# The beginning of a transformer-like layer on one core: loads, evictions and scoring reordered, and zero matmuls put into waits of TensorE

**Profiler page.** How to read it: one execution, slowest core, us unless ns; L and a number is a source line. 1 busy time by engine, 2 the same in 40 slices (tenths; PEclk the granted TensorE clock), 3 DMA queues, 4 the chain that set the end, 5 groups by cost and what they waited for, 6 DMA issues and landing times.

```text
span 2084.3 us, 37530 instructions
## 1 busy us (share of the span) xinstructions
PE 2056.9 (99%) x14050; PEld 2043.8 (98%) x14050; DVE 1096.9 (53%) x1609; ACT 835.5 (40%) x1173; POOL 72.1 (3%) x95
## 2 busy tenths in 40 slices
PE   8999999999999999999999999999999999999997
PEld 7899999999999999999999999999999999999997
DVE  5675767677766444334555544444444333344454
ACT  5543344544446433343444333333333323233343
POOL 1300000000002000000000000000000000000000
PEclk9999999999999999999999999999999999999999
DMA  6345545545544555554345545445444444444443
GB/s 187 100 142 152 162 143 151 152 143 145 152 144 125 151 151 151 155 156 141 128 154 161 155 148 160 144 139 161 150 139 154 156 146 151 151 140 142 151 131 111
DMA packets 299245, 306.18 MB, mean 147 GB/s; under 512 B 12192, under 2 KB 294904, under 8 KB 299201
## 3 DMA queue, kind: packets, MB, share of 16 engines
q1 hardware_dynamic: 295552, 295.34, 46.9%
q0 software_dynamic: 3616, 10.24, 1.6%
q10 hardware_dynamic: 32, 0.01, 0.0%
HBM read 297.36 MB, written 8.19 MB: 147 GB/s over the span
## 4 chain that ended last, share of the span: by engine, by line
PE 97%; DVE 1%; DMA 1%; ACT 0%; issue 0%; SPq 0%; DVEq 0%; ACTq 0%
PE M L526 26%; PE M L527 26%; PE M L528 26%; PE T L527 5%; PE T L528 5%; PE T L526 5%; DMA x_tok<-in_x_prompt 1%; PE T L719 0%; DVE w_lo L1253 0%; PE T L693 0%; PE S L686 0%; PE S L682 0%; DVE c_all L1580 0%; PE S L850 0%; PE S L586 0%
## 5 line engine op out<-in xcount | busy, mean ns | idle before, releaser
L1253 DVE TENSOR_TENSOR w_lo<-w_raw,w_hi 128x1024 fp32r<-128x1024 f32 (+1 forms) x556 | 670.9, 1221 | 582.9 <-ACT w_hi L892 569.1
L892 ACT ACTIVATE w_hi<-w_raw 128x1024 fp32r<-128x1024 f32 (+1 forms) x556 | 574.2, 1051 | 558.8 <-PE M L528 375.4
L526 PE MATMUL M<-h_hi,w_hi 128*128 128x320 f32 x1792 | 562.0, 314 | 0.5 <-DVE w_lo L1253 0.4
L528 PE MATMUL M<-h_hi,w_lo 128*128 128x320 f32 x1792 | 554.0, 309 | 0.0
L527 PE MATMUL M<-h_lo,w_hi 128*128 128x320 f32 x1792 | 553.9, 309 | 0.0
L526 PE MATMUL M<-o_hi,w_hi 128*128 128x320 f32 x1664 | 513.7, 309 | 0.0
L528 PE MATMUL M<-o_hi,w_lo 128*128 128x320 f32 x1664 | 513.4, 309 | 0.0
L527 PE MATMUL M<-o_lo,w_hi 128*128 128x320 f32 x1664 | 513.4, 309 | 0.0
L526 PEld LDWEIGHTS M<-h_hi,w_hi 128*128 128x128 f32 x1792 | 336.7, 188 | 2.8 <-issue 1.8
L527 PEld LDWEIGHTS M<-h_lo,w_hi 128*128 128x128 f32 x1792 | 336.7, 188 | 0.5
L528 PEld LDWEIGHTS M<-h_hi,w_lo 128*128 128x128 f32 x1792 | 336.4, 188 | 0.0
(11 more groups left out here) (320 smaller groups left out, 1351.7 us busy)
## 6 DMA issues: line engine op xcount, KB each, us to landing
w_raw<-in_w_in SPq DMA_DIRECT2D x208, 512.0 KB, 3.8
w_raw<-in_w_gate SPq DMA_DIRECT2D x88, 512.0 KB, 4.6
w_raw<-in_w_up SPq DMA_DIRECT2D x88, 512.0 KB, 4.5
w_raw<-in_w_down SPq DMA_DIRECT2D x88, 512.0 KB, 3.4
w_raw<-in_w_attn_out SPq DMA_DIRECT2D x32, 512.0 KB, 4.7
w_raw<-in_w_out SPq DMA_DIRECT2D x32, 512.0 KB, 3.5
w_raw<-in_w_conv_out SPq DMA_DIRECT2D x16, 512.0 KB, 3.5
x_tok<-in_x_prompt SPq DMA_DIRECT2D x4, 512.0 KB, 10.6
```

Source lines behind the costliest of these rows:

```text
L526: mm(out, w_hi[:, s, wc:wc + m], x_hi, start=start, stop=False)
L528: done = mm(out, w_lo[:, s, wc:wc + m], x_hi, start=False, stop=stop)
L892: act_fn(w_hi[:, s, 0:n], w_raw[:, s, 0:n], ACT.Copy).then_inc(hi_ready, 1)
L1253: v.tensor_tensor(w_lo[:, s, 0:n], w_raw[:, s, 0:n], w_hi[:, s, 0:n].bitcast(f32), ALU.subtract)\
```

**Starting point.**

| what | before |
|---|---|
| median of 3 runs | 2086.9 us (2085.47 to 2089.67) |
| the profiled execution | 2086.18 us, its span 2084.3 us |
| TensorE (PE) busy, whole span | 2056.9 us, 99% |
| VectorE busy, ScalarE busy | 1096.9 us (53%), 835.5 us (40%) |
| PE busy in 0-10, 40-50, 80-90 us | 6.49, 7.73, 7.57 us of 10 |
| granted clock in these three stretches | 1.00, 1.00, 1.00 |
| granted clock over the whole span | 0.995 |
| low half of the first query unit (w_lo) written | from 16.74 us, taking 1.23 us |
| first matmul of that unit | at 18.12 us |
| VectorE begins the token norms (line 1334) | at 41.17 us |
| ki_tok, the normed index keys, complete (line 1385) | at 48.68 us, taking 0.19 us |

**Task.**

```python
h = _rms_norm(x, g_mix)
z = h @ w_in
a, b, q, k, v, qi, ki, wi, ga, gb = jnp.split(z, SPLIT_POINTS, axis=-1)
qi = qi.reshape(B, T, IDX_HEADS, IDX_DIM)          # 16 heads of 64
ki = _layer_norm(ki, idx_ln_g, idx_ln_b)
...
logits = jnp.einsum('qhd,ld->qhl', qi, ki) * (IDX_DIM ** -0.5)
score = jnp.einsum('qh,qhl->ql', wi * (IDX_HEADS ** -0.5), jax.nn.relu(logits))
# then: top-k keys by score, attention over them, convolution branch, merge, feed-forward
```

**Modification.** Six edits, all in the first 130 us. The loads of x and of the first weights are issued in another order. Matmuls of zeros (written to a bank that the real work overwrites later) replace the five matmuls of the identity and are added at four other places. In `W_QI` rounds after the first, and behind the last round, the first pair is scored after the second unit instead of the third. ScalarE copies the finished query banks out before the relus of the second pair, and takes one weight half ahead of the first such copy. VectorE runs the token norms between two low halves instead of behind both.

```diff
-        IDX_AT = ((), (), (0, 1), (2, 3))
+        IDX_AT = (((), (), (0, 1), (2, 3)), *[((), (0, 1), (), (2, 3))] * 3)
...
+        still_zeroed = sem("still_zeroed")
+        still = hx_lo[:, KD - 2:KD, :].rearrange("p k t -> p (k t)")
...
-            for q in range(4):
+            def load_quarter(q):
                 c = slice(q * D // 4, (q + 1) * D // 4)
                 sp.dma_start(x_tok[:, :, c], a["x_prompt"][0].rearrange("(t p) c -> p t c", p=P)[:, :, c])\
                     .then_inc(x_in[q], 16)
-                load_first(q)
+
+            load_quarter(0)
+            load_quarter(1)
+            load_first(0)
+            load_first(1)
+            load_quarter(2)
+            load_first(2)
+            load_first(3)
+            load_quarter(3)
...
-            for _ in range(5):
-                mm(M[0][:, 0:P], ident[:], ident[:], start=True, stop=True)
+            def keep_busy(*counts):
+                for columns, count in zip((512, 256, 160), counts):
+                    for _ in range(count):
+                        mm(M[0][:, 0:columns], still[:, 0:P], still[:, 0:columns], start=True, stop=True)
+
+            pe.wait_ge(still_zeroed, 1)
+            keep_busy(3, 3, 3)
             pe.wait_ge(g_in, 16)
             tr(S0[:, 0:KD], rows[0:KD, :], ident[0:KD, 0:KD]).then_inc(g_T, 1)
+            keep_busy(3)
             pe.wait_ge(smp_in, 32)
...
+            keep_busy(2)
             prompt_quarter(0)
+            keep_busy(2)
             prompt_quarter(1)
+            keep_busy(3, 4, 4)
             for q in range(4):
                 first_key_unit(q)
...
-                    if u >= 2:
-                        score_index_heads(i, u - 2)
+                    if IDX_AT[i][u]:
+                        score_index_heads(i, IDX_AT[i][u][0] // 2)
...
             def last_index_heads(u):
-                if u == 2:
+                if u == 1:
                     pe.wait_ge(act_evac, at(ACT_EV, W_CONV, 0, 0))
-                if u in (2, 3):
-                    score_index_heads(W_QI.loops, u - 2)
+                if u in (1, 3):
+                    score_index_heads(W_QI.loops, u // 2)
...
+            high_half(W_QI, 0, 1)
             evac_index_queries(W_KI, 0, 7, 0)
-            high_half(W_QI, 0, 1)
             for i in range(W_QI.loops):
                 for u in range(4):
                     high_half(W_QI, i, u + 2)
...
-                    for hh in IDX_AT[u]:
+                    if u == 3:
+                        evac_index_queries(W_QI, i, 3, i + 1)
+                    for hh in IDX_AT[i][u]:
                         relu_head(i, hh)
                     if (i, u) in NORMED_AT:
                         normed_high(NORMED_AT.index((i, u)))
-                evac_index_queries(W_QI, i, 3, i + 1)
...
+            v.memset(still.bitcast(f32), 0.0).then_inc(still_zeroed, 1)
...
-            low_half(W_QI, 0, 0)
-            low_half(W_QI, 0, 1)
-
             def normed_low(q):
...
+            low_half(W_QI, 0, 0)
             token_norms()
+            low_half(W_QI, 0, 1)
```

More of the change, by code:

```diff
@@ L1013, in _ @@
                     high_half(W_CONV, i, u + 2)
-                    for hh in IDX_AT[u] if i0 == 0 and u < 4 else ():
+                    for hh in IDX_AT[3][u] if i0 == 0 and u < 4 else ():
                         relu_head(W_QI.loops, hh)
@@ L1451, in _ @@
                     low_half(W_CONV, i, u + 2)
-                    for hh in IDX_AT[u] if i == 0 and u < 4 else ():
+                    for hh in IDX_AT[3][u] if i == 0 and u < 4 else ():
                         add_head(W_QI.loops, hh)
```

**Estimate beforehand.** TensorE, busy 99% of the span, was taken to bound the kernel; 7.1 us of waits plus 3.4 us of lower clock made 10.5 us, giving 2076.5 us, 2073 to 2081 us in 8 of 10 cases.

**Outcome.** The kernel now needs 0.5% less time.

The changed kernel takes 2075.64 us in the median (2075.05 to 2079.59, 5 runs), the kernel before 2086.83 us (2085.47 to 2089.67, 5 runs): a ratio of 0.995, with a 95% interval of 0.9936 to 0.9963. The profiled execution of the changed kernel took 2076.01 us, its span is 2074.2 us, 10.1 us shorter than that of before.

The account below looks back on a forecast made before the run.

Parts of the forecast that it names:

- the sum given: Whole change: 7.1 us of TensorE waits plus 3.4 us for two falls of the clock, a gain of 10.5 us.
- The waits: TensorE in the query rounds: two waits of 2.4 us for query banks and one of 2.3 us for index keys go, 7.1 us.
- The keys: VectorE: token norms begun right after the statistics let the index keys be ready some 3 us sooner, more than the wait.
- The falls of the clock behind two of the waits: TensorE after two of the waits: each stretch of 3.4 us at 1.2 GHz costs 1.7 us, 3.4 us for both.
- The start: Reordered loads and zero matmuls before the first query unit at 18.12 us: should bring next to nothing.
- The reason given: First query unit waits for its weights' low half and the third x quarter; the same bytes stand ahead of both after reordering.
- The scoring moved one unit up: VectorE's moved additions delay a low half each round; with zero matmuls at 1.2 GHz, over 10.5 us, 2092 us; slower 0.02.

**Why the prediction was right.**

The prediction was 2076.5 us, a gain of 10.4 us; measured were 2075.64 us, 11.2 us. In the traces the part of the kernel in which the change gains, from the first matmul of the first query round to the end of the scoring, became 10.50 us shorter (92.30 to 81.80 us), and the sum given was 10.5 us.

The main cause of the gain is the order of work on ScalarE and VectorE, which held up TensorE three times. Three waits of 2.4, 2.4 and 2.3 us, two for query banks that ScalarE copied out only after four relus and one for index keys that VectorE began too late, are gone. With the copies alone put back behind the relus both waits of 2.4 us returned, the stretch grew by 6.30 us and the kernel took 2084.25 us; with the token norms put back behind both low halves (and a weight half on ScalarE with them) the wait of 2.27 us returned, the stretch grew by 4.05 us and the kernel took 2080.78 us. TensorE's timeline, before and after, cut at instructions that both kernels have, places the gain (us):

| piece of the stretch | before | changed | gain |
|---|---|---|---|
| first matmul of the rounds to the transposes of the index keys: the wait for the keys | 10.36 | 7.92 | 2.44 |
| to the second scoring of the first round: behind that wait | 11.74 | 9.94 | 1.80 |
| to the first matmul of the second round: the first wait for a bank | 3.90 | 1.40 | 2.50 |
| to the first matmul of the third round: behind that wait, and the second wait for a bank | 21.06 | 17.26 | 3.80 |
| to the end of the scoring | 45.24 | 45.28 | -0.04 |

Point by point:

- The waits, counted at 7.1 us: right, they go and nothing takes their place; they cost 7.4 us, 2.44 us for the keys and 2.50 us for each bank (from the scoring to the next round's first matmul 3.90 us both times before, 1.40 us after). The keys, which were to be ready some 3 us sooner, are ready 4.3 us sooner, counted from the start of the rounds. With the copies first and the norms earlier as the only edits in the old kernel, the stretch became 9.44 us shorter.
- The falls of the clock behind two of the waits, counted at 1.7 us each: the mechanism holds, the size is a little high. With the norms put back and their wait filled with matmuls that nobody reads, the clock stayed at 1.00 where it had been 0.57, and the stretch was 1.34 us shorter. Behind the wait for the keys 1.80 us went, 0.25 us of which may be no clock, since that much stayed in the filled kernel. Behind the first wait for a bank the next three units took 12.05 us, and at full clock, a round later, 10.73 us: 1.32 us. Part of the low clock that had been read from the mean over 60 to 70 us lay in the wait itself (mean 0.91 over its 2.40 us), where it costs nothing.
- The start, next to nothing: right for this change, but not safe. With the loads in the old order and without the zero matmuls the kernel took 2075.77 us, and the stretch behind took 81.80 us, the same as with them. In the changed kernel's trace the second x quarter came earlier (its wait fell from 2.4 to 0.6 us), but ScalarE waited 2.43 us for the first key weights until 14.21 us, the key unit began at 15.86 us instead of 13.27 us, and the query rounds began 0.33 us later than before. The reason given, that the path is set by bytes that both orders load first, holds for the third quarter, but the key weights were overlooked: they are now loaded behind another 512 KB, and their unit stands ahead of that quarter's transposes. ScalarE waited for them in four of the five traces with the new start, until 12.33 to 14.94 us, and in none of the three with the old one. Two kernels that both have the copies first, the norms earlier and the old scoring, and differ only in the start, took 2079.99 us with the new start and 2077.75 us with the old one, though on two chips.
- The scoring moved one unit up: the prediction named it only as a risk. That step was wrong in its sign. Put back alone, with the copies left first, a low half of the weights came 0.72 us late on VectorE, and the stretch grew by 1.08 us; with the two other edits alone in the old kernel it is the same wait and 1.06 us. In the kernel before, VectorE has the same dense stretch, with three additions that take 3.05 us from 85.00 us on, and no low half is late; there the wait for the bank had given it the time. Once that wait is gone its work stands back to back, from 73 to 89 us with the scoring put back, and the move is what spreads it.

So the sum was met with two small errors against each other: the waits cost 0.3 us more and the time behind them 0.3 us less than counted. That the two edits it counted on reach it only together with the move of the scoring, which it counted at nothing, is luck: alone they gave 9.44 us. The timed gain is 0.8 us above the predicted one, less than the runs of one kernel differ from each other (2075.05 to 2079.59 us). Falls of the clock that come in some executions and not in others are a part of such spreads, as far as the traces show: at the key unit, near the end (0.81 against 1.00 over 6 us, in a trace whose part behind the rounds was 1.23 us longer), and once at 630 us. What stays open is why the kernel with the scoring put back took 4.4 us more in time: its trace shows 1.08 us in the place of the edit and 1.49 us ahead of the rounds, where it has the new start as the changed kernel does, and only one of its six executions was traced.

**What to carry to other kernels.**

When one engine is the bottleneck and is held up by another engine's program order, look for the short instruction that it waits for (here two copies of 0.44 us) behind longer ones that nobody waits for yet, and move it ahead; the price of such a wait is the wait (here 2.4 to 2.5 us) and, in some cases, a stretch at the lower clock behind it (here 1.3 to 1.8 us). A wait that goes also takes away the slack in which a third engine caught up: look at that engine's busy stretches before the wait goes, and spread its work in the same change. A load moved ahead can make the loads that it passed come later: ask which unit of work those were for, and where it stands in the order of the engine that uses it.

**What the runs showed that was not expected.**

The same wait does or does not bring the clock down. The kernel before waited 2.4 us twice for the query banks; its windows of each wait and of the 4 us behind it:

```profile
62.20:64.60 2.40, 0.02 (x2) 0.00 (x0) 1.67 (x4) 2.26 (x6) 0.00 (x0) 0.91 0.24 38
64.60:68.60 4.00, 3.95 (x18) 3.98 (x19) 3.52 (x7) 3.93 (x7) 0.00 (x0) 0.63 0.38 117
83.30:85.70 2.40, 0.00 (x0) 0.02 (x1) 2.40 (x4) 2.31 (x6) 1.67 (x1) 1.00 0.00 0
85.70:89.70 4.00, 3.99 (x27) 4.00 (x28) 3.87 (x6) 4.00 (x8) 3.09 (x4) 1.00 0.47 135
```

A fall stands behind shorter waits too. Far behind the change, near 630 us, TensorE waits 1.2 us and then 0.4 us in every kernel; in the one with the copies and the norms alone the clock was 0.64 and 0.51 in the 4 us behind (two windows of 2 us), and in the one with only the start put back 1.00.

Zero matmuls in a wait of which over 2 us are left do not settle it either. At the start the changed kernel, and the one with the scoring put back, issue the same instructions; the wait ahead of the key unit is 2.27 us in the first and 2.12 us in the second. The windows of the key unit, in the changed kernel and then in the other:

```profile
15.80:18.00 2.20, 2.14 (x16) 2.16 (x17) 1.01 (x1) 2.07 (x4) 0.00 (x0) 1.00 1.10 353
```

```profile
15.80:19.20 3.40, 3.36 (x13) 3.17 (x14) 2.41 (x4) 3.01 (x6) 0.00 (x0) 0.51 0.91 288
```

The whole unit ran at 2.4 GHz in one and at 1.2 GHz in the other, though the longer wait was in the first. The Trainium skill, in "TensorE: Matmul & The Clock Gate", Part 1, says that the point at which the clock rises after a start varies from run to run; these two traces show the same of the stretch behind a wait. Over the five traces with the new start the query rounds began at 38.17 to 41.24 us, over the three with the old one at 37.98 to 38.71 us: the new start brings no gain in time, a begin of the rounds that is 1.4 us later in the mean, and a wider spread.

VectorE's additions doubled while GpSimd worked. In the kernel with the scoring put back, GpSimd forms `h_t` from 77.82 us for 4.81 us. VectorE's instructions by shape, before that (72.9 to 75.8 us) and in it (78.7 to 82.0 us), with the mean in ns of one at the end:

```profile
L1431 DVE SCALAR_TENSOR_TENSOR scr<-scr,w_grp,scr 64x320 f32<-64x320 f32 x1 | 0.6, 552 | 0.0
...
L1431 DVE SCALAR_TENSOR_TENSOR scr<-scr,w_grp,scr 128x256 f32<-128x256 f32 x1 | 0.5, 477 | 0.0
...
L1431 DVE SCALAR_TENSOR_TENSOR scr<-scr,w_grp,scr 128x256 f32<-128x256 f32 x1 | 1.1, 1106 | 0.0
L1431 DVE SCALAR_TENSOR_TENSOR scr<-scr,w_grp,scr 64x320 f32<-64x320 f32 x1 | 1.1, 1078 | 0.0
```

The same addition of 128x256 takes 477 ns alone and 1106 ns beside GpSimd, that of 64x320 552 and 1078 ns. The three additions of one head take 3.09 us instead of 1.31 us, which is more than the 0.72 us by which the low half behind them came late; in the kernel before (3.05 us from 85.00 us on) and in the changed one (2.77 us from 76.59 us on) they are as slow and no low half is late. The Trainium skill, in "SBUF — State Buffer", section "SBUF: two separate sides", says that VectorE, with two inputs in SBUF, and a GpSimd instruction that reads SBUF exclude each other for a whole instruction; these rows fit that, though no run here took GpSimd's work away to show it.
